# Reordering the seam between the output projection and the up projection in a hybrid decoder step

## The diff under test

In the first pass tile 7's output projection, which holds tile 3's transposes and eviction, is issued ahead of tile 6's root, reciprocal and normalisation; TensorE's own order stays the same there. After the loop, the root and scaling of the last tile but one are issued first; unit 0 comes ahead of the first remaining transposes, units 1 and 2 ahead of the second, unit 3 ahead of the third, units 4 and 5 ahead of the fourth. The rectifications and squarings of units 0 to 2, and of 3 and 4, are issued as groups behind the matmuls and transposes instead of one by one; from unit 5 on each follows its unit.

```diff
+            up_q = []
+
             def s4_unit(f, seg):
                 c0, n, kind = seg
                 b = banks.one()
                 lhs_mm(b, (ps_i, "up", f), None, hT, c0, n)
-                rl = RL[rot("rl", 3)][:, 0:n]
-                P.act(rl, PS[:, b, 0:n], AF.Relu, name="relu")
-                banks.give(b)
-                P.tt("dve", actT[:, f, c0:c0 + n], rl, rl, ALU.mult, name="sqr")
+                up_q.append((f, c0, n, b))
+
+            def s4_post():
+                while up_q:
+                    f, c0, n, b = up_q.pop(0)
+                    rl = RL[rot("rl", 3)][:, 0:n]
+                    P.act(rl, PS[:, b, 0:n], AF.Relu, name="relu")
+                    banks.give(b)
+                    P.tt("dve", actT[:, f, c0:c0 + n], rl, rl, ALU.mult, name="sqr")
...
-                return b
+                mixb[i] = b
...
             def s3_step(i):
-                b = s3_mm(i)
+                b = mixb[i]
...
-            def s4_first(f):
+            def s4_first(f, now=True):
                 s4_unit(f, tgs[0])
+                if now:
+                    s4_post()
 
             P.act(cs(65), cs(64), AF.Sqrt, name="warm")
             for i in range(NT):
+                if i not in mixb:
+                    s3_mm(i)
+                if i == 6 and NT == 8:
+                    s3_mm(7)
                 s3_step(i)
             for k in range(8):
                 W.free((ps_i, "o", k))
-            s3_T(NT - 4)
             s3_root(NT - 2)
             s3_xn(NT - 2)
-            s4_first(0)
-            s4_first(1)
+            s4_first(0, False)
+            s3_T(NT - 4)
+            s4_first(1, False)
+            s4_first(2, False)
             s3_T(NT - 3)
-            s4_first(2)
+            s4_post()
             s3_sq(NT - 1)
             s3_root(NT - 1)
             s3_xn(NT - 1)
+            s4_first(3, False)
             s3_T(NT - 2)
-            s4_first(3)
-            s4_first(4)
+            s4_first(4, False)
+            s4_post()
+            s4_first(5)
             s3_T(NT - 1)
-            for f in range(5, 8):
+            for f in range(6, 8):
                 s4_first(f)
             for f in range(32):
                 for seg in tgs:
                     if not (f < 8 and seg[0] == 0):
                         s4_unit(f, seg)
+                        s4_post()
                 W.free((ps_i, "up", f))
```

More of the change, by code:

```diff
@@ L815, in s4_unit @@
                 lhs_mm(b, (ps_i, "up", f), None, hT, c0, n)
-                rl = RL[rot("rl", 3)][:, 0:n]
-                P.act(rl, PS[:, b, 0:n], AF.Relu, name="relu")
-                banks.give(b)
-                P.tt("dve", actT[:, f, c0:c0 + n], rl, rl, ALU.mult, name="sqr")
+                up_q.append((f, c0, n, b))
[6 more added lines that the diff above has]
+                    P.tt("dve", actT[:, f, c0:c0 + n], rl, rl, ALU.mult, name="sqr")
             nxt = {}
+            mixb = {}
             def s3_cols(i):
```

## The program it belongs to

```python
    merged = gates[..., :D_MODEL] * ya + gates[..., D_MODEL:] * yb
    x = x + rmsnorm(merged @ w_o, g_post_mix)          # output projection, D_MODEL = 1024

    h2 = rmsnorm(x, g_pre_mlp)
    f = jnp.square(jax.nn.relu(h2 @ w_up)) @ w_down    # D_FF = 4096
    x = x + rmsnorm(f, g_post_mlp)
```

## Where the time went without the edit

| | |
|---|---|
| median of 3 runs | 998.84 us (997.48 to 999.25) |
| the profiled execution | 997.95 us |
| its span, slowest core | 996.9 us (all cores 996.4 to 996.9) |
| granted TensorE clock | 0.999 of full speed |
| busy: PE / DVE / ACT / POOL | 98% / 47% / 32% / 23% |
| share of the chain that ended last | PE 94% |

### Its profile

One profiled execution on the slowest core, in us unless ns is written; L12 is line 12 of the kernel. 1 busy time (PEld: TensorE's weight loads), 2 busy tenths in 40 slices (PEclk: granted clock), 3 DMA queues, 4 the chain that ended last, 5 costly groups with the idle time before them and its releaser, 6 DMA issues.

```text
span 996.9 us, 16428 instructions; the slowest of 8 cores (996.4 to 996.9 us)
## 1 busy us (share of the span) xinstructions
PE 979.6 (98%) x5463; PEld 484.9 (49%) x5463; DVE 473.5 (47%) x858; ACT 323.2 (32%) x639; POOL 230.1 (23%) x362
## 2 busy tenths in 40 slices
PE   7999999999999999999999999999999999999997
PEld 6544444444444444444445545555445555544444
DVE  4667855334634331251667886533365444301413
ACT  4422232227633333201333224222584333301111
POOL 7111211115421132032113242111362111120110
PEclk9999999999999999999999999999999999999999
DMA  9999999991782239489856366964209422231342
GB/s 216 177 179 143 123 135 129 115 155 29 117 130 82 74 95 234 148 211 146 201 80 78 54 83 86 258 91 65 37 8 127 89 66 73 74 117 43 94 118 85
DMA packets 46690, 113.76 MB, mean 114 GB/s; under 512 B 7056, under 2 KB 9360, under 8 KB 46352
## 3 DMA queue, kind: packets, MB, share of 16 engines
q0 software_dynamic: 40272, 91.51, 55.5%
q1 hardware_dynamic: 6048, 20.91, 6.7%
q10 hardware_dynamic: 288, 0.30, 0.1%
HBM read 164.20 MB, written 18.49 MB: 183 GB/s over the span
## 4 chain that ended last, share of the span: by engine, by line
PE 94%; issue 1%; DMA 1%; DVE 1%; ACT 1%; POOL 1%; DVEq 0%; ACTq 0%; POOLq 0%
PE PS L135 93%; DMA WS<-w_in 1%; ACT TM L152 1%; PE PS L139 1%; DVE AR L155 1%; POOL AR L155 0%; DVE TM L165 0%; ACT AR L152 0%; POOL AR L126 0%; ACT STAT L152 0%; DVE AR L165 0%; DVE STAT L442 0%; POOL WS L126 0%; DVEq L220 0%; DVE TM L155 0%
## 5 line engine op out<-in xcount | busy, mean ns | idle before, releaser
L135 PE MATMUL PS<-AR,WS 128*128 128x512 bf16 (+1 forms) x3664 | 656.6, 340 | 2.9 <-DVE STAT L442 1.6
L135 PEld LDWEIGHTS PS<-AR,WS 128*128 128x128 bf16 x3664 | 321.1, 98 | 328.8 <-issue 4.8
L135 PE MATMUL PS<-WS,AR 128*128 128x512 bf16 (+1 forms) x1392 | 296.2, 374 | 0.0
L152 ACT ACTIVATE TM<-PS 128x512 f32<-128x512 f32 (+3 forms) x252 | 140.3, 570 | 351.3 <-PE PS L135 349.4
L135 PEld LDWEIGHTS PS<-WS,AR 128*128 128x128 bf16 x1392 | 135.8, 98 | 154.3
L155 DVE TENSOR_TENSOR AR<-TM 128x512 bf16<-128x512 f32 (+1 forms) x200 | 120.1, 615 | 137.7 <-ACT TM L152 133.2
L126 POOL DMA_DIRECT2D WS<-wd_bf x96 | 51.8, 540 | 267.9 <-PE PS L135 261.3
L152 ACT ACTIVATE TM<-PS,CS 128x512 f32<-128x512 f32 (+1 forms) x80 | 49.6, 623 | 131.5 <-PE PS L135 123.5
L126 POOL DMA_DIRECT2D WS<-w_in x96 | 52.6, 556 | 165.3 <-PE PS L135 164.7
L442 DVE RECIPROCAL STAT<-STAT 128x1 f32<-128x1 f32 (+1 forms) x54 | 8.7, 162 | 135.2 <-ACT STAT L152 135.0
L155 DVE TENSOR_TENSOR TM<-PS,TM 128x512 f32<-128x512 f32 (+1 forms) x40 | 24.4, 610 | 95.3 <-PE PS L135 94.4
(11 more groups left out here) (62 smaller groups left out, 337.2 us busy)
## 6 DMA issues: line engine op xcount, KB each, us to landing
WS<-w_in POOLq DMA_DIRECT2D x96, 256.0 KB, 8.9
WS<-wd_bf POOLq DMA_DIRECT2D x96, 256.0 KB, 3.2
WS<-w_up POOLq DMA_DIRECT2D x64, 256.0 KB, 7.3
wd_bf<-w_dn POOLq DMA_DIRECT2D x8, 1024.0 KB, 37.2
y_p<-AR SPq DMA_DIRECT2D x15, 512.0 KB, 5.0
AR<-x_p SPq DMA_DIRECT2D x9, 512.0 KB, 15.2
WS<-w_oc POOLq DMA_DIRECT2D x16, 256.0 KB, 16.0
WS<-w_o POOLq DMA_DIRECT2D x16, 256.0 KB, 26.2
```

What stands on the lines that cost most here:

```text
L135: return self.add("pe", lambda e: e.matmul(out, lhsT, rhs, start=start, stop=stop), reads=[lhsT, rhs], writes=[out], signal=sig, name="mm")
L152: return self.add("act", lambda e: e.activation(out, in_, func, **kw), reads=rd, writes=wr, name=name)
```

## On the chip

Change in run time: -0.39%.

The changed kernel took 994.83 us (median of 7 runs), the kernel before 997.8 us beside it; the ratio is 0.9961 (95% interval 0.9951 to 0.9971), that is -3.9 us (-4.9 to -2.9). The two medians themselves lie only 3.0 us apart; the record doesn't say how the ratio weighs the executions. In a second comparison the medians lie 4.1 us apart (995.05 and 999.16 us) and the ratio was 0.9960 (0.9947 to 0.9973). The profiled execution has a span of 993.8 us, core by core 992.1 to 993.8 (before: 996.4 to 996.9), at a granted clock of 0.999 as before.

A forecast was written before the change was run, and what follows sets the result against it. The prediction took TensorE, busy 98% of the span, as the bound; about 1.8 us back in the second seam and 1.1 in the first summed to -2.9 us (-0.3%), giving 995.9 us, range 994.7 to 998.0.

The forecast's parts named there:

- Direction and mechanism: Both seams: one up-projection unit, about 1.73 us, before each waiting transpose covers any wait; faster by over 0.2% had chance 0.76.
- The size of the waits: TensorE's listed idle time ahead of transposes: 1.83 us in the first seam, 1.96 in the second, 3.79 us in all.
- Its deductions, 0.16, 0.6 and 0.2 us: Waiting expected to remain: 0.16 us in the second seam; in the first, 0.6 ahead of tile 5's transposes, perhaps 0.2 tile 7's.
- The price of the early eviction: First seam: tile 6's reciprocal comes about 0.7 us later, giving tile 5's transposes about 0.6 us of new waiting.
- The 0.2 us it feared ahead of tile 7's: First seam: perhaps 0.2 us of new waiting ahead of tile 7's transposes, from tile 6's later reciprocal.
- What the early eviction is for: First seam: unit 0 needs tile 3's eviction (1.21 us); moved ahead, it ends near 250.9, in time for 251.1.
- The groups: Both seams: rectifications held in groups, named as a danger that keeps banks and the last tile's normalisation late.
- The strongest other side: Both seams: queued evictions and grouped rectifications make TensorE wait about 2 us more each, about 1000 us; chance of slower 0.03.

## Review

### Why the time fell by 3.9 us, and where the prediction was right and wrong

The main cause is that TensorE, which bounds this kernel, hardly idles any more at the two seams between the output projection and the up projection, one in each pass over the rows. From the start of the last transposes within the output loop to the start of the last ones of the seam, and with the same work in between, the first seam went from 14.40 to 12.79 us and the second from 14.59 to 12.43. That is 3.77 us together; the ratio gives 3.9 (interval 2.9 to 4.9). Units of the up projection (eight matmuls of 512 columns each, then a rectification on ScalarE and a squaring on VectorE), which need four finished tiles of 128 rows only, run while ScalarE still scales the later tiles.

- **Direction and mechanism: right.** The prediction said that a unit (1.73 us) put before each waiting transpose covers its wait. It does: of the five waits 0.28 us of one is left, in the second seam, and a new one of 0.46 us stands ahead of tile 5's transposes in the first.
- **The size of the waits: too small, and this is the step that failed.** The prediction added the idle times listed in the trace before, 3.79 us, took 0.9 us off for what would remain, and forecast 2.9 us and 995.9 us. (Its deductions, 0.16, 0.6 and 0.2 us, are 0.96; it wrote 1.1 us for the first seam where 1.83 less 0.8 is 1.0.) A listed wait counts from the modelled end of the last matmul. From start to start each is 0.16 us longer (a unit's row is 1.89 us long while the next instruction starts after 1.73), so five waits were worth 4.59 us. Less the 0.9 us that remain (0.62 and 0.28, start to start) that is 3.7, against 3.77 in the seams. With the change in the second pass alone, that seam gave 2.23 us where its three listed waits add up to 1.96. The medians of the first comparison, 3.0 us apart, would by themselves fit the forecast; those of the second, 4.1 apart, and the 4.2 us by which every core's time from the first seam to the end shrank in the traces don't. The Trainium skill, in "TensorE: Matmul & The Clock Gate", section "Step-by-step: what each phase is for", says that a matmul's drain overlaps the next one's fill, so only an isolated one shows it; a matmul followed by a wait is such a one, and the 0.16 us by which a row runs past the next start agrees with that. They don't measure the drain: the Trainium skill says in "Perfetto Trace Analysis", section "Tensor Engine Instruction (MATMUL, LD_WEIGHTS)", that the ends of TensorE's rows are estimated.
- **The price of the early eviction: right.** In the first pass tile 3's eviction (VectorE's copy of its transposes out of PSUM) is issued ahead of tile 6's root and reciprocal. The prediction said that this reciprocal, behind the eviction, would come later and hold up tile 5's transposes by about 0.6 us. They came 8.44 us after tile 3's, against 7.77, and waited 0.62 us from start to start. The 0.2 us it feared ahead of tile 7's did not come: they followed the unit before them at once.
- **What the early eviction is for: right.** By the prediction the first unit, which reads tile 3, could start in time only with it. With everything else changed and this part left out, that unit waited 1.95 to 2.12 us and the first seam was worth 0.14 us instead of 1.61; the kernel took 0.9985 of the time before (0.9975 to 0.9994). With this part alone the first seam was 0.66 us longer than before.
- **The groups: mis-seen.** The prediction named the grouped rectifications only as a danger. They are a condition of the gain. With the order of units and transposes kept but each rectification and squaring issued behind its own unit, the ratio was 1.0001: VectorE stood idle 1.83 us for a rectification in front of an eviction that was ready, the last tile's reciprocal came 1.56 us later, and its transposes, which have no slack in the changed kernel, waited 1.52 us. The late normalisation that it feared from the groups came without them. No listed wait in the seams of the changed kernel is one for a bank (the only one is for tile 5's scaled rows), and a further wait of 0.69 us in the ungrouped kernel was for tile 7's eviction, which stood behind two squarings.
- **The strongest other side**, 1000 us through new waits of 2 us a seam, did not happen in the changed kernel.

So the three parts don't add: the early eviction alone loses 0.66 us of its seam, the early eviction and the unit order without the groups gain nothing, and with the groups all three gain 3.77 us. What stays open: why the same instructions take 0.1 to 0.2 us more or less in a stretch from one program to another (first seam 14.51 against 14.40, stretch between the seams 472.41 against 472.64), and from one set of runs to another (the changed kernel's wait ahead of tile 5's transposes, 0.46 us, was 0.24 when the kernel was measured again). Nor is it shown whether executions of the kernel before ever lose time to the clock falling in the first seam, as one core did in a kernel with the same instructions up to there. Such falls are rare if they happen at all: none of 280 spans of single cores was more than 2 us above their middle, against 5 of 72 in that kernel.

### What to carry to other kernels

At a seam between two stages, fill the bounding engine's waits with work whose inputs are complete, and then read the orders of the engines that feed it: an instruction that waits must not stand in front of one that is ready and feeds the last tile. Measure TensorE's waits from start to start and compare seams rather than whole spans; the listed idle time is low by what the last matmul's row runs past the next start, 0.16 us each here. Test such a change whole before its parts are judged, since a part that loses alone may be the condition of the rest.

### What the runs showed of the hardware

TensorE's granted clock fell from 1.0 to about 0.5 (2.4 to 1.2 GHz) after single idle times of about 2 us: 2.11 us on one core of the changed kernel without its early eviction, and 1.96 us on one core of the kernel with the change in the second pass alone. On the first of them the eight matmuls of the next unit took 3.46 us by their row instead of 1.89, on the second the next sixteen took 5.30 instead of 3.62; on both the clock was back at 1.0 within about 4 us. The seams lost 1.67 us against cores with the same wait and 1.47 us against the other cores. Two other cores of the first kernel idled 2.11 and 2.12 us at the same place and kept their clock, so the length of the idle time alone doesn't decide. It happens again and again: in each of the two kernels 4 of 9 executions had a core more than 2 us longer than the middle of all its cores, and none of the 45 compared of the changed kernel and the kernel before had. Since the slowest of eight cores sets the time, a drop on any one of them counts in full. The Trainium skill, in "TensorE: Matmul & The Clock Gate", section "HAM oscillation — how this bites in real kernels", tells of such drops in a loop that waits some 3 to 5 us at every step; these traces show them after one wait of about 2 us, in a kernel that is otherwise at full clock. With a cheap filler in the idle time, 24 small matmuls on the identity, all eight cores of the profiled execution stayed at full clock there.
